# Differential attention in a diffusion step: q and k transposed unsplit, with high and low parts formed from the transposed tile

## The chip, the cores and the metric

The kernel runs on one core of a Trainium2 chip. The metric is the device time of one execution in microseconds (us); a kernel's time is the median of its runs. The engines are named as in the profile: PE (TensorE matmuls) and PEld (its weight loads), DVE (VectorE), ACT (ScalarE), POOL (GpSimd) and SP (SyncE, which issues most of the DMAs).

## The reference

One inference step of a two-layer model on 1024 latent and 128 context tokens of width 1024. Layer 0 mixes tokens by differential attention, layer 1 by pooling; each is followed by 16 experts. The change touches the attention alone. Per head (8 of them, each with two score maps of width 64 and values of width 128):

```python
qs, ks_, vs = project_qkv(hs, attn_wqkv[a])
qs = apply_axial_rope(qs, cos, sin)
ks_ = apply_axial_rope(ks_, cos, sin)
k_all = jnp.concatenate([ks_, kc], axis=1)
v_all = jnp.concatenate([vs, cache_v[:, a]], axis=1)
...
qb = (q * (d ** -0.5)).reshape(b, nb, Q_BLOCK, h, 2, d)
s = jnp.einsum('bqhcd,bkhcd->bhcqk', qi, k)
p = jax.nn.softmax(s, axis=-1)
a = p[:, :, 0] - lam * p[:, :, 1]
return jnp.einsum('bhqk,bkhe->bqhe', a, v)
```

The context tokens attend to themselves only, without rotary positions; `kc` and `cache_v` are 128 cached keys and values.

## The kernel before

Stages run one after the other, with a barrier between them: set-up and norm, attention, output projection with routing, experts of layer 0, pooling with routing, experts of layer 1, final norm. In `attention` a loop over 8 heads runs on PE, ACT and DVE, each with its own instruction list in a fixed, hand-written order; semaphores tie the three together. SP loads weights and stores results.

Numbers of full precision are split for the matmul into a high part (rounded to fp32r) and a low part (the rest). A head has two parts.

**The projection loop**, 8 tiles t of 128 latent tokens. PE: `qkv` (L652), 24 matmuls of 384 columns, then `turn(h, t)`, which transposes tile t-1's q and k (for t = 0 the cached keys `kc`). DVE in tile t: `low(t)` (L933), `rotate(t)` (L917, L923 twice, L926: rotary positions, PSUM to `rot`), `modulate(t)` (L943 twice; for t = 0 L944 twice), an unrelated matrix-vector product laid alongside. ACT in tile t: `values` (L782, V out of PSUM; it waits until DVE's L923 has read the same bank), `high(t+1)` (L796), in tiles 1 to 6 the issue of one weight DMA for `modulate` (L863), then `evac(t)` (L800 for q, L805 for k).

The split stands ahead of the transpose: `high` copies `rot` into `part` twice, rounded, `low` subtracts it, and PE turns the pieces so that the high part and the low part come out on different partition halves. A tile takes four transposes for q (L660: for each of the two maps, high above low and low above high) and two for k (L666). ACT then copies them out of PSUM into `qs` (scaled by 64 ** -0.5) and `kk`. The ninth tile, the context tokens, is projected in three pieces around the start of the scores; the first two pieces (18 matmuls) stand around `turn(h, 8)`.

**The score part**, 9 query tiles n in a software pipeline. PE: `scores` (L700), 6 matmuls of 384 columns for each of two maps, transposes of the probabilities (L714), product with V (L729). DVE: `row_max` (L950) for each map and `difference` (L957, L958, L961). ACT: `exp` (L826), copies of the transposed probabilities (L836), of the output (L893). The first `scores` wait for the last k of the loop (`qk_evac`). The context tile's split and transposes (`turn_ctx`) stand inside this pipeline, at n = 1 and n = 2.

Of the kernel before, what the change touches and what calls it, by code (L numbers as in the profile page):

```python
# [85 lines left out]
def rope_tables():  # L86
# [8 lines left out]
    both = lambda m: np.concatenate([m, m], axis=1).astype(np.float32)  # L95
# [23 lines left out]
def build(nc, a, out):  # L119

    with ExitStack() as ctx:
# [109 lines left out]
        ctab, at = sb("ctab", [P, LT, VD], att_at)  # L231
        stab, at = sb("stab", [P, LT, VD], at)
# [289 lines left out]
        def attention(hTh, hTl, off):  # L522
# [5 lines left out]
            with Stage() as st:  # L528
# [6 lines left out]
                qs, off = sb("qs", [P, 2, 2, N_TOK], off, F32R)  # L535
                kk, off = sb("kk", [P, 2, KEYS + N_CTX], off, F32R)
# [3 lines left out]
                part, off = sb("part", [P, 2, 4, 3, HD], off, F32R)  # L540
# [12 lines left out]
                for n in ("kc_in vc_in qkv_mm v_done rot_done rot_T qk_evac S_mm hi_ok lo_ok "  # L553
                          "mx_done exp_done comb_step a_done aT_mm PT_ok pv_mm o_evac wmA_used "
                          "modcol_mm modc_done rope_part w_hi w_lo wo_hi wo_lo").split():
                    S[n] = sem(st, "at_" + n)
# [9 lines left out]
                NR = TT + 2  # L566
# [73 lines left out]
                def _(pe):  # L640
# [16 lines left out]
                    def turn_q(src, b):  # L657
                        for s in range(2):
                            for m in range(2):
                                last = nc.tensor.transpose(bank[:, b, (2 * s + m) * P:(2 * s + m + 1) * P],  # L660
                                                           src[:, s, m * HD:(m + 2) * HD], ident[:])
                        return last

                    def turn_k(src, b):
                        for s in range(2):
                            last = nc.tensor.transpose(bank[:, b, s * P:(s + 1) * P], src[:, 2 + s, 0:2 * HD], ident[:])  # L666
                        return last

                    def parts(i):
                        return part[:, i % 2].rearrange("p i m d -> p i (m d)").bitcast(F32)  # L670
# [12 lines left out]
                    def turn_ctx(h, i):  # L683

                        if i == 0:
                            pe.wait_ge(S["lo_ok"], (TT + 1) * h + TT + 1)
                            turn_q(parts(TT), 7).then_inc(S["rot_T"], 1)
                        else:
                            pe.wait_ge(S["qk_evac"], NR * h + TT + 1)
                            turn_k(parts(TT), 7).then_inc(S["rot_T"], 1)  # L690

                    def scores(h, n, s):
                        if n:
                            pe.wait_ge(S["exp_done"], 2 * TT * h + 2 * n + s - 1)
                        elif s == 0:
                            pe.wait_ge(S["qk_evac"], NR * h + TT)
                        blocks = [(b, 384 * b, 384) for b in range(3)] if n < LAST else [(0, KEYS, N_CTX)]
                        for b, k0, width in blocks:
                            for m in range(2):
                                last = nc.tensor.matmul(bank[:, 3 * s + b, 0:width], qs[:, s, m, n * P:(n + 1) * P],  # L700
                                                        kk[:, s, k0:k0 + width], start=(m == 0), stop=(m == 1))
# [16 lines left out]
                    def times_v(h, n, first, stop):  # L718

                        if n == 0 and first == 0:  # L720
                            pe.wait_ge(S["vc_in"], 16 * h + 16)
                            pe.wait_ge(S["qk_evac"], NR * h + NR)
                        if first == 0:
                            pe.wait_ge(S["o_evac"], TT * h + n + 1)
                        tiles = range(LT + 1) if n < LAST else [LT + 1]
# [17 lines left out]
                    with pe.Fori(0, H) as h:  # L743
# [7 lines left out]
                        for n in range(TT + 2):  # L751
                            if n < TT:
                                scores(h, n, 0)
                            if n == 2:
                                turn_ctx(h, 1)
# [6 lines left out]
                            if n == 1:  # L762
                                turn_ctx(h, 0)
# [10 lines left out]
                def _(act):  # L774
# [10 lines left out]
                    def high(h, i):  # L785

                        if i == 0:
# [1449 lines left out]
```

## Time and profile before

| | |
|---|---|
| median of 3 runs | 3475.84 us (3475.18 to 3476.31) |
| profiled execution, its own time | 3477.22 us |
| its span | 3475.3 us |
| PE busy, PEld busy | 3212.8 us (92%), 3085.9 us (89%) |
| DVE busy | 1608.8 us (46%) |
| ACT busy | 792.8 us (23%) |
| POOL busy | 285.1 us (8%) |
| attention, from its first projection to its last product with V | 72.3 to 857.7 us |
| one head (second head: first matmul to that of the next) | 171.79 to 269.84 us, 98.05 us |

Busy shares are averages over seven stages with different limits: what a change in the attention is worth has to be read from rows of the attention. In the timeline a row is one instruction or several of the same kind in sequence; two rows of an engine overlap where the second starts before the first has drained, so an instruction's cost to the one behind it is the distance of the starts, not the duration.

### The profile page before, as it was taken

How to read it: one execution, taken by the hardware profiler on the slowest of the kernel's cores; microseconds unless marked ns; L12 is line 12 of the kernel's file. 1: busy time of each engine (PE TensorE's matmuls, PEld its weight loads, DVE VectorE, ACT ScalarE, POOL GpSimd, SP SyncE). 2: the span in 40 equal slices, each digit the busy share in tenths (PEclk: the TensorE clock that was granted, in tenths of full speed). 3: DMA queues.
4: the chain of work that ended last, by engine and by line, in shares of the span. 5: the costliest groups of instructions: out<-in, count | busy, mean ns of one | idle time of the engine just before them, and what ended most of it. 6: DMA issues, size and time to landing. Idle time of an engine off the chain costs nothing. (4 is left out here: it accounts for less than half of the span.)

```text
span 3475.3 us, 60609 instructions
## 1 busy us (share of the span) xinstructions
PE 3212.8 (92%) x24075; PEld 3085.9 (89%) x24075; DVE 1608.8 (46%) x2782; ACT 792.8 (23%) x1821; POOL 285.1 (8%) x398
## 2 busy tenths in 40 slices
PE   6999999998967999999999999739999999999995
PEld 3888889888857999999999999739999999999994
DVE  5666666667554344434433443663332332233232
ACT  3555555556210100010011001420001001100101
POOL 2000000000100110011001000300000100100011
PEclk8999999999978999999999999869999999999997
DMA  6011111112348788888888888458886887888673
GB/s 214 27 50 52 52 52 44 49 45 80 127 151 291 268 307 300 281 273 307 300 273 280 309 300 194 127 173 283 297 282 235 293 289 247 270 299 282 232 273 121
DMA packets 426852, 723.81 MB, mean 208 GB/s; under 512 B 22261, under 2 KB 346390, under 8 KB 426678
## 3 DMA queue, kind: packets, MB, share of 16 engines
q1 hardware_dynamic: 404308, 671.55, 55.8%
q0 software_dynamic: 15200, 38.94, 4.8%
q10 hardware_dynamic: 7298, 12.73, 1.3%
q8 instruction: 26, 0.43, 0.1%
q14 instruction: 20, 0.16, 0.0%
HBM read 674.91 MB, written 48.26 MB: 208 GB/s over the span
## 5 line engine op out<-in xcount | busy, mean ns | idle before, releaser
L1660 PE MATMUL bank<-ex_xT,ring 128*128 128x144 f32 x11264 | 1392.9, 287 | 15.8 <-issue 8.6
L1660 PEld LDWEIGHTS bank<-ex_xT,ring 128*128 128x128 f32 x11264 | 1386.1, 190 | 23.6 <-issue 23.5
L1677 PE MATMUL bank<-ex_hid,ring 128*128 128x144 f32 x5632 | 699.2, 286 | 0.0
L1677 PEld LDWEIGHTS bank<-ex_hid,ring 128*128 128x128 f32 x5632 | 692.7, 190 | 0.0
L1699 ACT ACTIVATE ex_ge<-bank 128x432 f32<-128x432 f32 (+1 forms) x128 | 64.1, 501 | 1296.2 <-PE bank L1660 1296.2
L1762 DVE RECIPROCAL ex_t<-ex_t 128x432 f32<-128x432 f32 (+1 forms) x128 | 336.4, 2628 | 4.5
L1761 DVE TENSOR_SCALAR ex_t<-ex_ge 128x432 f32<-128x432 f32 (+1 forms) x128 | 46.9, 366 | 609.4 <-ACT ex_ge L1699 609.4
L1707 ACT ACTIVATE ex_yT<-bank,modc 128x128 f32<-128x128 f32 x256 | 95.4, 373 | 766.8 <-PE bank L1677 766.8
L1781 DVE TENSOR_SCALAR ex_yeC<-bank,valC 128x128 f32<-128x128 f32 x32 | 11.2, 350 | 548.7 <-PE bank L1691 548.7
L950 DVE TENSOR_REDUCE nm<-bank 128x1 f32<-128x1152 f32 x144 | 176.5, 1235 | 72.3 <-PE bank L700 72.3
L652 PE MATMUL bank<-whh,hTh 128*128 128x384 f32 x576 | 200.9, 349 | 8.0 <-DVE whl L969 8.0
L700 PE MATMUL bank<-kk,qs 128*128 128x384 f32 (+1 forms) x800 | 172.8, 351 | 34.4 <-ACT P L826 34.4
L652 PE MATMUL bank<-whh,hTl 128*128 128x384 f32 x576 | 193.6, 336 | 0.0
L652 PE MATMUL bank<-whl,hTh 128*128 128x384 f32 x576 | 193.6, 336 | 0.0
L1606 POOL DMA_INDIRECT xres_lat<-ex_ye,ex_si x32 | 52.3, 1635 | 1702.6 <-ACT ex_ye L1713 1702.6
L700 PEld LDWEIGHTS bank<-kk,qs 128*128 128x128 f32 x800 | 133.3, 188 | 56.2 <-ACT P L826 54.3
L826 ACT ACTIVATE P<-bank,nm 128x1152 f32<-128x1152 f32 x128 | 156.2, 1221 | 56.2 <-DVE nm L950 56.2
L729 PE MATMUL bank<-V,PT 128*128 128x128 f32 x1168 | 152.6, 276 | 4.1 <-ACT PT L836 4.1
L729 PEld LDWEIGHTS bank<-V,PT 128*128 128x128 f32 x1168 | 143.8, 194 | 6.0 <-ACT PT L836 6.0
L1767 DVE TENSOR_TENSOR ex_hid<-ex_t,bank 128x432 f32<-128x432 f32 (+1 forms) x128 | 72.6, 567 | 157.1 <-PE bank L1660 157.1
L1749 DVE SCALAR_TENSOR_TENSOR ex_macc<-ex_wm,silu,ex_macc 128x384 f32<-128x384 f32 x224 | 128.3, 615 | 2.3
L652 PEld LDWEIGHTS bank<-whh,hTh 128*128 128x128 f32 x576 | 108.8, 189 | 9.5 <-DVE whl L969 8.3
(261 smaller groups left out, 3133.3 us busy)
## 6 DMA issues: line engine op xcount, KB each, us to landing
ring<-in_expert_w_gate SPq DMA_DIRECT2D x96, 1536.0 KB, 8.7
ring<-in_expert_w_up SPq DMA_DIRECT2D x96, 1536.0 KB, 12.3
ring<-in_expert_w_down SPq DMA_DIRECT2D x96, 1536.0 KB, 12.1
ring<-in_expert_w_gate SPq DMA_DIRECT2D x32, 1024.0 KB, 6.2
ring<-in_expert_w_up SPq DMA_DIRECT2D x32, 1024.0 KB, 8.7
ring<-in_expert_w_down SPq DMA_DIRECT2D x32, 1024.0 KB, 18.5
ex_wm<-in_w_mod SPq DMA_DIRECT2D x16, 1536.0 KB, 10.5
wraw<-in_attn_wqkv SPq DMA_DIRECT2D x64, 192.0 KB, 3.1
```

The lines of the kernel that those rows point to most:

```text
L652: last = nc.tensor.matmul(bank[:, 6 + t % 2, 0:3 * VD], x[:, c, t * P:(t + 1) * P], y[:, c], start=(n == 0), stop=(n == 3 * DC - 1))
L700: last = nc.tensor.matmul(bank[:, 3 * s + b, 0:width], qs[:, s, m, n * P:(n + 1) * P], kk[:, s, k0:k0 + width], start=(m == 0), stop=(m == 1))
L729: last = nc.tensor.matmul(bank[:, 7, 0:VD], PT[:, i * P:(i + 1) * P], V[:, j], start=(i == 0), stop=(i == len(tiles) - 1))
L826: nc.scalar.activation(dst[:, 0:KEYS].rearrange("p (b n) -> p b n", b=3), bank[:, 3 * s:3 * s + 3, 0:384], ACT.Exp, bias=nm[:, s:s + 1], a ...
L950: nc.vector.tensor_reduce(nm[:, s:s + 1], src, AX.XY if n < LAST else AX.X, ALU.max, negate=True).then_inc(S["mx_done"], 1)
L1660: last = nc.tensor.matmul(bank[:, banks[j % 2], f * CAP:(f + 1) * CAP], wv[:, c, f * P:(f + 1) * P], xT[:, c], start=(c == 0), stop=(c == ...
L1677: last = nc.tensor.matmul(bank[:, YB[m // 3], (m % 3) * CAP:(m % 3 + 1) * CAP], wv[:, q, m * P:(m + 1) * P], hid[:, f], start=(f == 0), st ...
L1699: nc.scalar.activation(ge[:, j % 2, 0:nf * CAP], bank[:, GB[j % 2], 0:nf * CAP], ACT.Exp, scale=-1.0).then_inc(S["exp_ok"], 1)
L1707: nc.scalar.activation(yT[:, m, 0:P], src[:, 0:P], ACT.Copy, scale=gate[:, 0:1])
L1749: last = (nc.vector.scalar_tensor_tensor(dst, wm[:, c], k, dst, ALU.mult, ALU.add) if c else nc.vector.tensor_scalar(dst, wm[:, c], k, Non ...
L1762: step.link(nc.vector.reciprocal(t2[:, 0:n], t1[:, 0:n]))
L1767: nc.vector.tensor_tensor(hid[:, PIECE0[j]:PIECE0[j] + nf].rearrange("p f s -> p (f s)"), t1[:, 0:n], bank[:, UB[j % 2], 0:n], ALU.mult).t ...
```

## The change

The transposes take `rot` as it is: one for q, one for k (`kc` alone in tile 0). Both land in one PSUM bank, with map 0 on partitions 0 to 63 and map 1 on 64 to 127. The split is made behind the transpose. ACT's `high` copies, for each map, q and k rounded to partitions 0 to 63 of a new tile `qk`, and q once more to partitions 64 to 127; DVE's `low` subtracts these copies from the PSUM tile and writes the difference to the opposite half. So in each tile ACT has four copies of 64 partitions where it had L796, L800 and L805, and DVE has four subtractions of 64 partitions where it had L933; PE has two transposes where it had six. `values` and the weight DMA now stand ahead of the whole of `high(t)` on ACT; on DVE `low(t)` stands behind `rotate(t)` and ahead of `modulate(t)`. The factor 64 ** -0.5 goes into the rotary tables (which double in size) and, for the context tile, into a multiply. `turn_ctx` is one step at n = 1, its `low` stands at n = 2. The cached keys move to the front of the key order. The scores wait for `lo_ok`.

```diff
@@ turn @@
-                        pe.wait_ge(S["lo_ok"], (TT + 1) * h + i + 1)
+                        if i:
+                            pe.wait_ge(S["rot_done"], TT * h + i)
+                        else:
+                            pe.wait_ge(S["kc_in"], 16 * h + 16)
                         if i >= 2:
-                            pe.wait_ge(S["qk_evac"], NR * h + i - 1)
+                            pe.wait_ge(S["lo_ok"], NR * h + i - 1)
...
                         if i:
-                            turn_q(parts(i), i % 2)
-                        turn_k(parts(i), 3 + i % 2).then_inc(S["rot_T"], 1)
+                            nc.tensor.transpose(bank[:, i % 2, 0:P], rot[:, (i - 1) % 2, 0:VD], ident[:])
+                        key = rot[:, (i - 1) % 2, VD:2 * VD] if i else kc[:]
+                        nc.tensor.transpose(bank[:, i % 2, P:2 * P], key, ident[:]).then_inc(S["rot_T"], 1)
@@ scores @@
-                            pe.wait_ge(S["qk_evac"], NR * h + TT)
+                            pe.wait_ge(S["lo_ok"], NR * h + TT)
...
@@ high, on ACT @@
-                        act.wait_ge(S["rot_done"], TT * h + i)
-                        if i >= 2:
-                            act.wait_ge(S["rot_T"], NR * h + i - 1)
-                        r = rot[:, (i - 1) % 2].rearrange("p (i d) -> p i d", d=HD).unsqueeze(2).to_broadcast([P, 4, 2, HD])
-                        nc.scalar.activation(part[:, i % 2, :, 0:3:2], r, ACT.Copy).then_inc(S["hi_ok"], 1)
+                        act.wait_ge(S["rot_T"], NR * h + i + 1)
+                        b = 7 if i == TT else i % 2
+                        for n in range(2):
+                            half = slice(n * HD, (n + 1) * HD)
+                            if i == 0:
+                                last = nc.scalar.activation(qk[0:HD, n, 1, 0:P], bank[half, b, P:2 * P], ACT.Copy)
+                                continue
+                            nc.scalar.activation(qk[0:HD, n, 0:2, i * P:(i + 1) * P],
+                                                 bank[half, b, 0:2 * P].rearrange("p (m n) -> p m n", m=2), ACT.Copy)
+                            last = nc.scalar.activation(qk[HD:2 * HD, n, 2, i * P:(i + 1) * P], bank[half, b, 0:P], ACT.Copy)
+                        last.then_inc(S["hi_ok"], 1)
@@ low, on DVE @@
-                        nc.vector.tensor_tensor(part[:, i % 2, lo:4, 1], src.rearrange("p (i d) -> p i d", d=HD),
-                                                part[:, i % 2, lo:4, 0].bitcast(F32), ALU.subtract).then_inc(S["lo_ok"], 1)
+                        for n in range(2):
...
+                            nc.vector.tensor_tensor(qk[HD:2 * HD, n, 0:2, i * P:(i + 1) * P],
+                                                    bank[half, b, 0:2 * P].rearrange("p (m n) -> p m n", m=2),
+                                                    qk[0:HD, n, 0:2, i * P:(i + 1) * P].bitcast(F32), ALU.subtract)
+                            last = nc.vector.tensor_tensor(qk[0:HD, n, 2, i * P:(i + 1) * P], bank[half, b, 0:P],
+                                                           qk[HD:2 * HD, n, 2, i * P:(i + 1) * P].bitcast(F32), ALU.subtract)
+                        last.then_inc(S["lo_ok"], 1)
@@ head, on ACT @@
                         for t in range(LT):
                             values(h, t)
-                            high(h, t + 1)
                             if 1 <= t < DC - 1:
...
-                            evac(h, t)
-                        evac(h, LT)
+                            high(h, t)
+                        high(h, LT)
@@ head, on DVE @@
                         for t in range(LT):
+                            rotate(h, t)
                             low(h, t)
-                            rotate(h, t)
                             modulate(h, t)
                         low(h, LT)
...
-                            if n == 1:
+                            if n == 2:
                                 low(h, TT)
                             if n:
                                 difference(h, n - 1)
```

How the instructions stand on ACT in one middle tile of the projection loop, before (V is the copy of the values, part the split of q and k, qs and kk the turned q and k, wmA the weights of `modulate`):

```order
L782 ACTIVATE V<-bank 128x128
L792 REGISTER_ALU
L796 ACTIVATE part<-rot 128x4x2x64
L863 ISA
L863 DMA wmA<-in_w_mod 128x512
L809 REGISTER_ALU
L800 ACTIVATE qs<-bank 128x4x128
L805 ACTIVATE kk<-bank 128x2x128
```

and the same tile with the change (lines of the changed kernel; qk holds high and low parts of both):

```order
L766 ACTIVATE V<-bank 128x128
L826 ISA
L826 DMA wmA<-in_w_mod 128x512
L771 REGISTER_ALU
L778 ACTIVATE qk<-bank 64x2x128
L780 ACTIVATE qk<-bank 64x128
L778 ACTIVATE qk<-bank 64x2x128
L780 ACTIVATE qk<-bank 64x128
```

The DMA issue moved ahead of everything that ACT does to q and k, and the work that the subtraction waits for now stands behind V.

On DVE, the same tile before (m are the two products of the rotation, acc the sum of `modulate`):

```order
L917 TENSOR_TENSOR m_654<-bank,ctab 128x256
L923 TENSOR_TENSOR m_655<-bank,stab 128x8x16 x2
L925 REGISTER_ALU
L926 TENSOR_TENSOR rot<-m_654,m_655 128x256
L943 SCALAR_TENSOR_TENSOR acc<-wmA,silu,acc 128x512 x2
L930 REGISTER_ALU
L933 TENSOR_TENSOR part<-rot,part 128x4x64
```

and with the change:

```order
L878 TENSOR_TENSOR m_652<-bank,ctab 128x256
L883 TENSOR_TENSOR m_653<-bank,stab 128x8x16 x2
L885 REGISTER_ALU
L886 TENSOR_TENSOR rot<-m_652,m_653 128x256
L890 REGISTER_ALU
L898 TENSOR_TENSOR qk<-bank,qk 64x2x128
L901 TENSOR_TENSOR qk<-bank,qk 64x128
L898 TENSOR_TENSOR qk<-bank,qk 64x2x128
L901 TENSOR_TENSOR qk<-bank,qk 64x128
L912 SCALAR_TENSOR_TENSOR acc<-wmA,silu,acc 128x512 x2
```

The subtractions moved from the end of the tile to a place between the rotation and `modulate`, and the wait for ACT (L890) moved with them.

## Rows read from the trace of the kernel before

**Rows 1.** Busy time by stretch, projection loop of one head (PE, PEld, DVE, ACT, POOL, clock).

```profile
171.50:210.00 38.50, 38.50 (x237) 38.05 (x237) 20.39 (x51) 12.30 (x29) 0.00 (x0) 1.00 0.35 99
```

**Rows 2.** Timeline of PE: one tile's transposes (start us, us, instruction).

```profile
185.32 0.60 PE L660 MATMUL bank<-ident,part 128*128 128x128 f32 x4
185.76 0.38 PE L666 MATMUL bank<-ident,part 128*128 128x128 f32 x2
```

**Rows 3.** Timeline of DVE: one tile of the loop, and the last tile's start.

```profile
180.69 0.42 DVE L917 TENSOR_TENSOR m<-bank,ctab 128x256 f32<-128x256 f32 x1 [1.91 <-PE bank L652]
181.03 0.48 DVE L923 TENSOR_TENSOR m<-bank,stab 128x128 f32<-128x128 f32 x2
...
181.89 1.41 DVE L943 SCALAR_TENSOR_TENSOR acc<-wmA,silu,acc 128x512 f32<-128x512 f32 x2
183.22 0.42 DVE L933 TENSOR_TENSOR part<-rot,part 128x256 fp32r<-128x256 f32 x1
...
209.71 0.42 DVE L917 TENSOR_TENSOR m<-bank,ctab 128x256 f32<-128x256 f32 x1 [1.91 <-PE bank L652]
```

**Rows 4.** Timeline of ACT: the same tile, with its DMA issue.

```profile
181.55 0.28 ACT L782 ACTIVATE V<-bank 128x128 f32<-128x128 f32 x1 [2.95 <-DVE m L923]
182.01 0.64 ACT L796 ACTIVATE part<-rot 128x512 fp32r<-128x512 f32 x1 [0.18 <-DVE rot L926]
182.15 0.34 ACTq L863 DMA_DIRECT2D wmA<-in_w_mod  x1
182.61 0.60 ACT L800 ACTIVATE qs<-bank 128x512 fp32r<-128x512 f32 x1
```

**Rows 5.** Timeline of ACT: copies of 128 and of 256 columns back to back.

```profile
219.84 0.27 ACT L782 ACTIVATE V<-bank 128x128 f32<-128x128 f32 x1
220.00 0.63 ACT L796 ACTIVATE part<-rot 128x512 fp32r<-128x512 f32 x1
...
226.07 0.37 ACT L805 ACTIVATE kk<-bank 128x256 fp32r<-128x256 f32 x1
226.34 0.60 ACT L836 ACTIVATE PT<-bank 128x512 f32<-128x512 f32 x1
```

**Rows 6.** Timeline of DVE, routing stage: a copy on partitions from 0, then from 32.

```profile
925.63 0.23 DVE L1447 TENSOR_SCALAR mx_ap<-mx_sm,mx_st 128x16 f32<-128x16 f32 x1
925.77 0.27 DVE L1454 COPY mx_af<-bank 16x128 f32<-16x128 f32 x1
...
983.49 0.23 DVE L1447 TENSOR_SCALAR mx_ap<-mx_sm,mx_st 128x16 f32<-128x16 f32 x1
983.75 0.28 DVE L1454 COPY mx_af<-bank 16x128 f32<-16x128 f32 x1
```

**Rows 7.** Timeline of PE: the first scores of the same head.

```profile
214.62 2.35 PE L700 MATMUL bank<-kk,qs 128*128 128x384 f32 x12
```

**Rows 8.** Timeline of DVE in the score part: the context tile's subtraction, and later slack.

```profile
221.36 0.41 DVE L933 TENSOR_TENSOR part<-rot,part 128x256 fp32r<-128x256 f32 x1
...
231.22 1.36 DVE L950 TENSOR_REDUCE nm<-bank 128x1 f32<-128x1152 f32 x1 [1.87 <-PE bank L700]
```

**Rows 9.** Timeline of PE and busy time by stretch: a stall at the routing's end.

```profile
1007.41 3.60 PE L1220 MATMUL bank<-mx_wrg,mx_h 128*128 128x16 f32 x16 [3.32 <-ACT mx_h L1333]
...
1008.00:1010.00 2.00, 2.00 (x12) 2.00 (x11) 0.00 (x0) 0.00 (x0) 0.00 (x0) 0.50 0.96 258
```

**Rows 10.** Timeline of PE: the first projection matmuls, behind a long stall.

```profile
72.74 0.52 PE L652 MATMUL bank<-whl,hTh 128*128 128x384 f32 x1
...
75.30 0.43 PE L652 MATMUL bank<-whh,hTh 128*128 128x384 f32 x1
75.57 0.34 PE L652 MATMUL bank<-whl,hTh 128*128 128x384 f32 x1
```

**Rows 11.** The second rotary table's load: SP's timeline, and its KB and us to landing.

```profile
47.79 0.66 SPq L344 DMA_DIRECT2D stab<-in_rope_sin  x1
...
stab<-in_rope_sin SPq DMA_DIRECT2D x1, 512.0 KB, 6.7
```

More of the change, by code:

```diff
@@ L94, in rope_tables @@
     sin = np.concatenate([-np.sin(row), np.sin(row), -np.sin(col), np.sin(col)], axis=1)
-    both = lambda m: np.concatenate([m, m], axis=1).astype(np.float32)
+    scale = np.float32(HD ** -0.5)
+    both = lambda m: np.concatenate([m * scale, m * scale, m, m], axis=1).astype(np.float32)
     return both(cos), both(sin)
@@ L699, in scores @@
                             for m in range(2):
-                                last = nc.tensor.matmul(bank[:, 3 * s + b, 0:width], qs[:, s, m, n * P:(n + 1) * P],
-                                                        kk[:, s, k0:k0 + width], start=(m == 0), stop=(m == 1))
+                                last = nc.tensor.matmul(bank[:, 3 * s + b, 0:width], qk[:, s, 2 * m, PAST + n * P:PAST + (n + 1) * P],
+                                                        qk[:, s, 1, k0:k0 + width], start=(m == 0), stop=(m == 1))
                         last.then_inc(S["S_mm"], 1)
@@ L721, in times_v @@
                             pe.wait_ge(S["vc_in"], 16 * h + 16)
-                            pe.wait_ge(S["qk_evac"], NR * h + NR)
+                            pe.wait_ge(S["lo_ok"], NR * h + NR)
                         if first == 0:
                             pe.wait_ge(S["o_evac"], TT * h + n + 1)
-                        tiles = range(LT + 1) if n < LAST else [LT + 1]
+                        tiles = [LT, *range(LT)] if n < LAST else [LT + 1]
                         for i, j in list(enumerate(tiles))[first:stop]:
@@ L928, in low @@
                     def low(h, i):
-                        dve.wait_ge(S["hi_ok"], (TT + 1) * h + i + 1)
-                        lo = 0 if i else 2
-                        src = rot[:, (i - 1) % 2] if i else kc[:]
-                        nc.vector.tensor_tensor(part[:, i % 2, lo:4, 1], src.rearrange("p (i d) -> p i d", d=HD),
-                                                part[:, i % 2, lo:4, 0].bitcast(F32), ALU.subtract).then_inc(S["lo_ok"], 1)
+                        dve.wait_ge(S["hi_ok"], NR * h + i + 1)
+                        b = 7 if i == TT else i % 2
+                        for n in range(2):
+                            half = slice(n * HD, (n + 1) * HD)
+                            if i == 0:
+                                last = nc.vector.tensor_tensor(qk[HD:2 * HD, n, 1, 0:P], bank[half, b, P:2 * P],
+                                                               qk[0:HD, n, 1, 0:P].bitcast(F32), ALU.subtract)
+                                continue
+                            nc.vector.tensor_tensor(qk[HD:2 * HD, n, 0:2, i * P:(i + 1) * P],
[4 more added lines that the diff above has]
+                        last.then_inc(S["lo_ok"], 1)
                     def modulate(h, c):
```

77 lines of the change are left out of this document (18 added, 59 removed).

## The prediction

> **What bounds the kernel now.** I read the busy time by stretch first, then the timelines of PE, DVE and ACT over one head, then the waits inside them. In the projection loop PE is never idle: 38.50 of 38.50 us, at a granted clock of 1.00, that is 2.4 GHz, while DVE is busy for 20.39 and ACT for 12.30 [rows 1]. So a tile there costs what PE takes: 4.84 us, from the first rotation product of tile 1 at 180.69 to that of tile 7 at 209.71, divided by 6 [rows 3]. DVE and ACT hide behind it: before each rotation DVE waits 1.91 us for PE [rows 3]. Six of PE's steps in a tile are transposes; four of them take from 185.32 to 185.76, so 0.11 us each [rows 2]. That is the part that the change attacks, and PE alone would show a gain. The question is whether the work that it gives to ACT and DVE still fits under a tile of PE.
>
> **What PE loses.** Four transposes fewer in each of tiles 1 to 8: 4 x 0.11 = 0.44 us. PE's own tile falls to 4.40 us. Everything below is measured against this number, because PE stays the bound only if DVE's tile is shorter.
>
> **DVE's tile after the change.** Before, the subtraction stood last in a tile and its input came from ACT while DVE did other work. Now it stands between the rotation and the matrix-vector product, and it waits for four copies on ACT, which wait behind V, which waits for this tile's rotation products. That closes a ring through both engines. Counted from a rotation's first product:
>
> - V starts 0.86 us later, at 181.55 against 180.69 [rows 3, 4].
> - The weight DMA now stands directly behind V. Its issue starts 0.14 after the copy ahead of it (182.15 against 182.01), takes 0.34, and the next copy starts 0.12 after its end: 0.60 from copy to copy [rows 4]. Before, this lay in PE's shadow.
> - Four copies: 256, 128, 256 and 128 columns. Back to back a 256-column copy costs 0.27 and one of 128 columns 0.16 [rows 5]; I take 0.27 + 0.17 + 0.27, and 0.28 for the last to drain, 0.99 in all. That they cover 64 partitions gives nothing back: on DVE a copy of 16 partitions and 128 columns takes 0.28, as a product of 128 partitions does (0.48 for two that start 0.20 apart) [rows 3, 6].
> - 0.04 for the semaphore, as from the end of the second product (181.03 + 0.48) to V [rows 3, 4].
> - Four subtractions. 256 columns cost 0.34 (180.69 to 181.03), 128 columns 0.20 (0.48 for two, 0.28 for one that drains) [rows 3, 6]. That is 1.08 if they overlap. But each writes the opposite partition half of the one ahead of it. In the routing stage the same copy follows the same instruction at a distance of 0.14 when it goes to partition 0 (925.63 to 925.77) and at 0.26 when it goes to partition 32 (983.49 to 983.75): changing the partitions costs the overlap, 0.12 us [rows 6]. Three changes inside the four and one towards the product make 0.48; total 1.56.
> - The product, 1.33 from 181.89 to 183.22 [rows 3]. The next rotation reads PSUM on partition 0 where the last read was on 64; no row shows an instruction between the two reads, so this costs between 0 and 0.12, and I take 0.12, as the nearest row changes its input in the same way [rows 6]. 1.45.
>
> Sum: 0.86 + 0.60 + 0.99 + 0.04 + 1.56 + 1.45 = 5.50 us. This is more than PE's 4.40, and more than the 4.84 of now. So the loop becomes bound by DVE and ACT, and PE waits about 1.1 us in each tile.
>
> The Trainium skill, page "VectorE: DVE Perf Modes", section "Two Vector instructions with no wait between them", states a rule that speaks against this change: a Vector instruction whose inputs or output start in another 32-partition group than the last ones of the same memory is held until all earlier ones have finished. The trace agrees for a change of input and output together, 0.26 against 0.14 [rows 6]; by the rule the step from the product to the next rotation is held too, and the tile is 5.50; with that one step free it would be 5.38.
>
> **Sum per head.** Tiles 1 to 6, first product to first product: 6 x (5.50 - 4.84) = +3.96. Tile 0 transposes only the cached keys, once instead of twice, and stays bound by PE: -0.11. Behind tile 7 there is no DMA: V at 0.86, copies at 1.03 to 2.02, subtractions from 2.06 to the product at 3.62, the last tile's subtractions from 5.07, drained 1.52 later at 6.59, scores at 6.63. Now they start 4.91 after that product (209.71 to 214.62) [rows 3, 7]: +1.72. In the score part the context tile's subtraction leaves its place ahead of the first `difference`, which saves one 256-column step, -0.34 [rows 3, 8]; its four successors stand one round later, ahead of 1.87 us in which DVE waits for PE [rows 8], and I cost their 1.5 us at nothing (uncovered: 1.5). Together +5.23.
>
> **The clock.** PE waits longer in front of the scores. The rotation of tile 7 is written 0.86 + 0.42 = 1.28 us after its first product [rows 3, 4, 8]; then come two transposes and six projection matmuls, the last of which ends at some 2.7, so PE idles for 3.9 us before the scores at 6.63. It idles ahead of those transposes as well: the twelve matmuls before them are done 3.6 us after the product of tile 6, which leaves 5.50 + 1.32 - 3.6 = 3.2. A stall of 3.32 us ended at 0.50, that is 1.2 GHz [rows 9]. Behind a stall, eight matmuls of 384 columns went at 0.32 each from 72.74 to 75.30 before they were faster [rows 10]; a fast one adds (2.35 - 0.34) / 11 = 0.18 to a row of them [rows 7, 10]. The six matmuls of the first scores then take 6 x 0.14 = 0.84 longer, on the path (first maximum, first exponential, second scores). I take +0.84; the ends are 0, if the clock holds, and 1.1, if all eight slow ones count. The 1.1 us waits inside a tile are a third of that stall, and I cost them no clock.
>
> Costed at nothing: the rotary tables are twice as large. The second is asked for at 47.79 and lands 6.7 us later [rows 11]; another 6.7 still ends before the first projection at 72.3. If that cover were gone, it would cost 6.7 once.
>
> Eight heads: 8 x (5.23 + 0.84) = +48.6. The profiled execution took 3477.2 us, 1.4 above the median of the runs; so 3525.8 on its scale, **3524** as a median.
>
> **The rivals.**
>
> - *ACT loses its overlap too.* Its copies change halves as DVE's do. All ACT rows here start at partition 0, so the cost is between 0 and three times 0.13 (the 0.11 that a copy drains beyond its step, with a little more), 0.39 a tile. I took 0, by ACT's own steps [rows 5]; the other end gives 7 x 0.39 x 8 = +22, **3547**.
> - *DVE keeps its overlap.* Against it stands the copy to partition 32 [rows 6]; for it, that the four subtractions lie on halves, not on 16 partitions. Then the tile is 5.50 - 5 x 0.12 = 4.90, the loop gains nothing (6 x 0.06 = +0.36), the scores come at 0.86 + 0.17 + 0.99 + 0.04 + 1.08 + 1.33 + 1.16 + 0.04 = 5.67, 0.76 later than now, and with -0.11, -0.34 and the clock's 0.84 a head is 1.5 longer: **3488**.
> - *Faster: PE stays the bound.* It decides at a DVE tile of 4.40. This needs no holding and the DMA issue off the path (4.90 less the 0.60 - 0.17 that the issue adds is 4.47, nearly there). The loop then gains 6 x 0.44 + 0.11 and the score part 0.34, the scores still come 0.76 later, -2.3 a head without a clock loss: **3457**. Against it speaks that ACT's next copy waited for the issue [rows 4].
> - *The change doesn't do what it says*: the order shows the two transposes and the four copies and subtractions on 64 partitions, so that falls away.
>
> **How the numbers follow.** My forecast 0.48, ACT's loss 0.27, no holding 0.13, PE-bound 0.06, and 0.06 for about the same time by parts that cancel. 0.2% (7 us) is about what a measurement of this kernel can tell from no change. Slower by more than that: 0.48 + 0.27 and most of 0.13, 0.86; within it 0.07; faster 0.07. The range runs from just below the no-holding case, 3486, to 3555, above ACT's loss with the context step uncovered; both outer cases belong to 8 in 10.
>
> **What would show it.** In the changed profile: PE with some 1.1 us of wait in each tile of the loop; rotation products 5.5 us apart; in DVE's timeline steps of about 0.46 and 0.32 between the subtractions, and a wait of some 1.2 us for ACT in front of them; V and the first copy 0.60 apart where a DMA issue stands between; the first scores 6.6 us behind the last product; half clock at the scores' start. Rotation products less than 4.8 us apart would make the forecast wrong, and so would a head at or below 98 us.

## The result, and the profile after

The changed kernel takes **3543.77 us** (median of 4 runs, 3543.02 to 3545.28), the kernel before, timed beside it, 3475.51: a ratio of 1.0197, with a 95% interval of 1.0179 to 1.0215. That is 68 us slower; 48 were forecast. The profiled execution has a span of 3541.2 us. Of its page, the busy time of the engines:

```profile
PE 3199.8 (90%) x23779; PEld 3070.3 (87%) x23779; DVE 1697.6 (48%) x3014; ACT 780.9 (22%) x1893; POOL 284.4 (8%) x398
```

PE's busy time is 13 us shorter than before (3212.8) and the kernel is slower all the same: what was lost is waiting. Busy time by stretch of the second head, for the loop from the rotation product of tile 1 to that of tile 7, then for the 2 us in which the clock falls, and for the stretch in which the first scores run (columns as in [rows 1]):

```profile
189.40:223.85 34.45, 29.40 (x170) 28.05 (x168) 24.48 (x60) 9.45 (x30) 0.00 (x0) 1.00 0.20 54
...
226.00:228.00 2.00, 0.94 (x5) 0.43 (x3) 1.69 (x5) 1.50 (x5) 0.00 (x0) 0.60 0.00 0
228.00:236.00 8.00, 5.31 (x17) 5.31 (x18) 4.99 (x8) 1.31 (x2) 0.00 (x0) 0.50 0.00 0
```

Six tiles take 34.45 us, 5.74 each, where they took 4.84; PE, never idle there before [rows 1], is idle for 5.05 of them. Behind the loop the granted clock is 0.50, that is 1.2 GHz. One tile on DVE (the changed kernel's L878 and L883 are the rotation products, L886 the rotation's sum, L898 and L901 the subtractions, L912 the matrix-vector product):

```profile
200.90 0.42 DVE L878 TENSOR_TENSOR m<-bank,ctab 128x256 f32<-128x256 f32 x1
...
203.70 0.42 DVE L898 TENSOR_TENSOR qk<-bank,qk 64x256 fp32r<-64x256 f32 x1 [1.52 <-ACT qk L780]
204.13 0.28 DVE L901 TENSOR_TENSOR qk<-bank,qk 64x128 fp32r<-64x128 f32 x1
204.43 0.43 DVE L898 TENSOR_TENSOR qk<-bank,qk 64x256 fp32r<-64x256 f32 x1
204.87 0.29 DVE L901 TENSOR_TENSOR qk<-bank,qk 64x128 fp32r<-64x128 f32 x1
205.19 1.42 DVE L912 SCALAR_TENSOR_TENSOR acc<-wmA,silu,acc 128x512 f32<-128x512 f32 x2
206.64 0.42 DVE L878 TENSOR_TENSOR m<-bank,ctab 128x256 f32<-128x256 f32 x1
```

The rotation product no longer waits for PE (no bracket; 1.91 us before [rows 3]); DVE waits 1.52 us for ACT instead, between rotation and subtractions. The same tile on ACT:

```profile
201.75 0.28 ACT L766 ACTIVATE V<-bank 128x128 f32<-128x128 f32 x1 [3.83 <-DVE m L883]
201.88 0.34 ACTq L826 DMA_DIRECT2D wmA<-in_w_mod  x1
202.33 0.38 ACT L778 ACTIVATE qk<-bank 64x256 fp32r<-64x256 f32 x1 [0.30 <-issue]
202.72 0.27 ACT L780 ACTIVATE qk<-bank 64x128 fp32r<-64x128 f32 x1
203.00 0.38 ACT L778 ACTIVATE qk<-bank 64x256 fp32r<-64x256 f32 x1
203.39 0.27 ACT L780 ACTIVATE qk<-bank 64x128 fp32r<-64x128 f32 x1
```

ACT in turn waits 3.83 us for DVE's rotation products. Neither engine is full and each waits for the other: that is the ring. PE's idle time isn't spread over all tiles. Its transposes need only the rotation of the tile before, so it is ahead of DVE at first and runs without a wait; this lead shrinks from tile to tile, and from 208.05 on PE waits ahead of each pair of transposes (1.03 us there). The waits behind that, up to the first scores:

```profile
213.78 0.32 PE L667 MATMUL bank<-ident,rot 128*128 128x128 f32 x1 [1.11 <-DVE rot L886]
219.53 0.32 PE L667 MATMUL bank<-ident,rot 128*128 128x128 f32 x1 [1.14 <-DVE rot L886]
225.26 0.33 PE L667 MATMUL bank<-ident,rot 128*128 128x128 f32 x1 [3.19 <-DVE rot L886]
230.69 4.21 PE L686 MATMUL bank<-qk 128*128 128x384 f32 x12 [3.75 <-DVE qk L901]
```

The twelve matmuls of the first scores take 4.21 us, against 2.35 [rows 7]. How long a head takes is read from the last instruction of a head on DVE; in the timeline of the changed kernel its first and seventh are

```profile
177.07 0.17 DVE L985 TENSOR_TENSOR modc<-bank,bmod 128x8 f32 x1 [0.70 <-PE bank L725]
...
817.29 0.17 DVE L985 TENSOR_TENSOR modc<-bank,bmod 128x8 f32 x1 [0.70 <-PE bank L725]
```

so (817.29 - 177.07) / 6 = 106.70 us a head. Before, the same instruction (L1016 there):

```profile
168.22 0.17 DVE L1016 TENSOR_TENSOR modc<-bank,bmod 128x8 f32 x1 [0.70 <-PE bank L739]
...
756.59 0.17 DVE L1016 TENSOR_TENSOR modc<-bank,bmod 128x8 f32 x1 [0.70 <-PE bank L739]
```

That is 98.06 a head. 8 x 8.64 = 69 us, and the same instruction of the last head starts at 928.84 against 860.56 before, 68.3 later: the whole loss lies in the heads of the attention.

### The profile page after: what moved, and what is told of

The parts are those of the page before. It is cut to its first block and busy times, and to the rows that moved or that the text cites. A ratio compares the mean times of both kernels' runs of the same rounds, so it can differ in the third digit from the quotient of the medians.

```text
span 3541.2 us, 60115 instructions
## 1 busy us (share of the span) xinstructions
PE 3199.8 (90%) x23779; PEld 3070.3 (87%) x23779; DVE 1697.6 (48%) x3014; ACT 780.9 (22%) x1893; POOL 284.4 (8%) x398
## 5 line engine op out<-in xcount | busy, mean ns | idle before, releaser
L686 PE MATMUL bank<-qk 128*128 128x384 f32 (+1 forms) x800 | 186.7, 372 | 68.4 <-ACT P L791 41.3
L686 PEld LDWEIGHTS bank<-qk 128*128 128x128 f32 x800 | 147.2, 205 | 90.4 <-ACT P L791 59.7
```

Of the source, the lines that this page charges most:

```text
L686: last = nc.tensor.matmul(bank[:, 3 * s + b, 0:width], qk[:, s, 2 * m, PAST + n * P:PAST + (n + 1) * P], qk[:, s, 1, k0:k0 + width], start ...
```

## The experiments

My theory was the ring: rotation on DVE, V, DMA issue and copies on ACT, subtractions and product on DVE, next rotation. It says that any edit that shortens this path helps, whichever engine it is on, until PE's 4.40 us are reached. The rivals were: the amount of work on DVE or ACT sets the tile; the steps are set by what the instructions read, not by the partition halves; and the clock costs nothing. Each kernel below is the changed kernel with the edit shown (for e7 and e8, which build on e1, the edit against e1). In the table a tile is the distance of two rotation products in the second head, and a head that of its last instruction on DVE from the one before, the mean over heads two to seven (to six for e8).

| edit | us (median) | ratio to before, interval | tile | us a head |
|---|---|---|---|---|
| the change | 3543.8 | 1.0179 to 1.0215 | 5.74 | 106.70 |
| e1 product first | 3465.9 | 0.9958 to 0.9981 | 4.41 | 96.6 |
| e2 DMA issue behind | 3526.2 | 1.0123 to 1.0157 | 5.33 | 104.2 |
| e3 no change of half | 3487.7 | 1.0021 to 1.0044 | 4.85 | 99.5 |
| e4 PE kept busy | 3536.3 | 1.0153 to 1.0187 | 5.74 | 105.47 |
| e5 one change at a time | 3539.3 | 1.0167 to 1.0198 | 5.62 | 105.6 |
| e6 = e1 + e2 | 3465.5 | 0.9961 to 0.9982 | 4.41 | 96.7 |
| e7 = e1 + PE kept busy | 3463.0 | 0.9948 to 0.9976 | 4.41 | 96.20 |
| e8 = e1 + shorter end | 3456.6 | 0.9929 to 0.9956 | 4.41 | 95.28 |
| e9 copies ahead of V | 3468.5 | 0.9970 to 0.9989 | 4.41 | 96.9 |

**e1: DVE's product ahead of its subtractions.**

```diff
 rotate(h, t)
-low(h, t)
 modulate(h, t)
+low(h, t)
```

> In the loop DVE's matrix-vector product stands ahead of the four subtractions instead of behind them; nothing else differs from the changed kernel. My theory: the loop is slow because of a ring, rotation on DVE, V, DMA issue and four copies on ACT, four subtractions and the product on DVE, next rotation, 5.74 us round, in which DVE waits some 1.5 us for ACT. With the product ahead of the subtractions that wait is filled by the product's 1.3 us, the ring is 1.3 us shorter, so about 4.4 us, which is what PE needs: PE waits next to nothing in tiles 2 to 7, the first scores start some 5.4 us behind the last rotation product instead of 6.8. Per head 6 x 1.3 + 1.4 = 9 us less than the changed kernel, 8 heads 74: about 3465 us, level with or a little under the kernel before. Rival (no ring: the sum of the work on DVE or ACT, or the clock, sets the tile): the order of the product on DVE changes nothing, 5.7 us a tile and 3544.

Measured: 3465.9 us, 78 less than the changed kernel and 11 less than the kernel before. In DVE's timeline of e1 two rotation products in sequence, and between them where the wait for ACT has gone:

```profile
184.73 0.42 DVE L878 TENSOR_TENSOR m<-bank,ctab 128x256 f32<-128x256 f32 x1
...
185.92 1.41 DVE L912 SCALAR_TENSOR_TENSOR acc<-wmA,silu,acc 128x512 f32<-128x512 f32 x2
187.53 0.42 DVE L898 TENSOR_TENSOR qk<-bank,qk 64x256 fp32r<-64x256 f32 x1 [0.20 <-ACT qk L780]
...
189.14 0.42 DVE L878 TENSOR_TENSOR m<-bank,ctab 128x256 f32<-128x256 f32 x1
```

The product fills the wait, 0.20 us of which is left, and the tile is 4.41. By stretch, PE from the product of tile 1 to that of tile 7:

```profile
180.31:206.79 26.48, 26.48 (x159) 26.29 (x157) 23.95 (x60) 9.48 (x30) 0.00 (x0) 1.00 0.26 71
```

PE is busy for all 26.48 us. The work is the same as in the changed kernel, instruction by instruction; its order on one engine was worth 78 us. So the amount of work isn't the cause.

**e2: the DMA issue behind ACT's copies.**

```diff
+high(h, t)
 if 1 <= t < DC - 1:
     act.dma_start(wmA[...])
-high(h, t)
```

> In the loop ACT's four copies stand ahead of the issue of the weight DMA instead of behind it. The weight transfer is asked for some 1.4 us later. My theory: the issue is on the ring. The step from V to the first copy falls from 0.59 to the 0.17 that it has in tile 7, where no DMA stands, so tiles 1 to 6 go from 5.74 to 5.3 us: 6 x 0.42 x 8 = 20 us less than the changed kernel, 3524. Rival (the issue is hidden because ACT waits for PE's transposes there): no change, 3544. A third outcome, slower than 3544, if the later transfer makes the product wait.

Measured: 3526.2, tile 5.33 (rotation products at 194.35 and 199.68), 2 us from the theory's number. In ACT's timeline of e2:

```profile
195.21 0.28 ACT L766 ACTIVATE V<-bank 128x128 f32<-128x128 f32 x1 [3.83 <-DVE m L883]
195.38 0.36 ACT L778 ACTIVATE qk<-bank 64x256 fp32r<-64x256 f32 x1
195.53 0.34 ACTq L827 DMA_DIRECT2D wmA<-in_w_mod  x1
195.76 0.27 ACT L780 ACTIVATE qk<-bank 64x128 fp32r<-64x128 f32 x1
```

V to the first copy is 0.17 us. The issue starts while the first copy runs, although it stands behind all four in the program, and delays none of them. So the weights are asked for hardly later than in the changed kernel (0.32 us behind V, against 0.13), not 1.4 us later as expected.

**e3: the same copies and subtractions without a change of partitions.** Both cover all 128 partitions and the subtractions are made in place.

```diff
-nc.scalar.activation(qk[0:HD, n, 0:2, ...], bank[half, ...], ACT.Copy)
-last = nc.scalar.activation(qk[HD:2 * HD, n, 2, ...], bank[half, ...], ACT.Copy)
+nc.scalar.activation(qk[:, n, 0:2, ...], bank[:, ...], ACT.Copy)
+last = nc.scalar.activation(qk[:, n, 2, ...], bank[:, ...], ACT.Copy)
...
-nc.vector.tensor_tensor(qk[HD:2 * HD, n, 0:2, ...], bank[half, ...], qk[0:HD, n, 0:2, ...], ALU.subtract)
+nc.vector.tensor_tensor(qk[:, n, 0:2, ...], bank[:, ...], qk[:, n, 0:2, ...], ALU.subtract)
```

> The copies and the subtractions cover all 128 partitions, in the same number and with the same columns, and subtract in place, so that none of them starts in another partition half than the one ahead of it. Left out: the scores are formed of the low parts alone, the high parts being overwritten. My theory: each change of half costs the overlap with the instruction ahead, on both engines. Steps between the subtractions then fall from 0.43 / 0.29 / 0.44 / 0.33 to about 0.34 / 0.20 / 0.34 / 0.20, those between the copies from 0.39 / 0.28 / 0.39 to 0.27 / 0.17 / 0.27, and the product to the next rotation from 1.45 to 1.33: a tile of 5.74 falls by 0.36 + 0.34 + 0.12, to 4.9. 6 x 0.8 + 0.8 behind the loop, 8 heads: about 45 us less, 3500. Rival (the steps are set by what the instructions read and write, PSUM to a tile, and not by the halves): the same steps, 5.74 and 3544.

Measured: 3487.7, where 3500 was expected; tile 4.85. In ACT's timeline of e3, one tile's copies:

```profile
195.64 0.38 ACT L777 ACTIVATE qk<-bank 128x256 fp32r<-128x256 f32 x1 [0.30 <-issue]
195.92 0.27 ACT L779 ACTIVATE qk<-bank 128x128 fp32r<-128x128 f32 x1
196.08 0.39 ACT L777 ACTIVATE qk<-bank 128x256 fp32r<-128x256 f32 x1
196.34 0.30 ACT L779 ACTIVATE qk<-bank 128x128 fp32r<-128x128 f32 x1
```

and in DVE's timeline of e3 the first subtractions of the same tile:

```profile
196.67 0.42 DVE L896 TENSOR_TENSOR qk<-bank,qk 128x256 fp32r<-128x256 f32 x1 [1.19 <-ACT qk L779]
197.01 0.28 DVE L899 TENSOR_TENSOR qk<-bank,qk 128x128 fp32r<-128x128 f32 x1
197.21 0.41 DVE L896 TENSOR_TENSOR qk<-bank,qk 128x256 fp32r<-128x256 f32 x1
```

Twice the partitions and nearly the same duration of each instruction, but ACT's starts lie 0.28 / 0.16 / 0.26 apart instead of 0.39 / 0.28 / 0.39, DVE's 0.34 / 0.20 instead of 0.43 / 0.30. It is the change of partitions that costs the overlap, on both engines, about 0.1 us each time; copying half the partitions gains nothing. (e3 also doubles the partitions. That 64 partitions alone don't cost the overlap on ACT is in the fence of e2: a copy of 64 partitions that starts on the same half as V follows it after 0.17 us.) The tile is still above PE's 4.40, so without these losses the ring would still have bound the loop: they make up 0.89 of the 1.34 us by which the change's tile exceeds 4.40. Of the 12 us that the expectation missed, the tile makes about 4 (0.89 instead of 0.8) and the start of the scores 3 (5.63 us behind the last rotation product, so 1.21 earlier than in the changed kernel, instead of 0.8); the rest was not traced.

**e4: PE kept busy at the loop's end.**

```diff
+warm(16)
 turn(h, LT)
 qkv(h, LAST, *CUTS)
+warm(20)
...
+def warm(n):
+    for _ in range(n):
+        nc.tensor.matmul(bank[:, 2, 0:3 * VD], hTh[:, 0, 0:P], whh[:, 0], start=True, stop=True)
```

> Sixteen extra matmuls of 384 columns stand on PE ahead of the last transposes of the loop and twenty ahead of the first scores, into a bank that nobody reads there; they only keep PE busy while it would wait. My theory: PE's waits of 3.2 and 3.75 us lower the granted clock from 2.4 to 1.2 GHz, and the first scores take 4.2 us for twelve matmuls instead of 2.35, which is on the path. With PE busy the clock stays at 1.00, the twelve take 2.35 again, and a head is 1.2 to 1.8 us shorter: 9 to 14 us less than the changed kernel, 3530 to 3535. Rival (what the clock costs lies in the shade of DVE and ACT): no change, or slower by what the extra matmuls overrun, up to 0.5 us a head, 3548.

Measured: 3536.3, 7.5 less than the changed kernel; predicted were 9 to 14. The first scores of the second head, in PE's timeline of e4, take as long as before the change:

```profile
229.87 2.37 PE L690 MATMUL bank<-qk 128*128 128x384 f32 x12 [0.46 <-DVE qk L907]
```

They have not moved (6.84 us behind the last rotation product in both, at 229.87 and 223.03 here), and a head is 105.47 us instead of 106.70. So the clock costs 1.23 us a head, 9.8 in all. At the end of the attention stage e4 is 9.6 us ahead, and 2.7 of it are gone by the end of the span. Most of that goes in the next stage, again by the clock: in the first 36 us behind the attention the granted clock is 0.95 in the changed kernel and 0.86 in e4, as it was in the kernel before, and the work that follows stands 2.4 us later. So what the edit gained in the heads is as forecast, and the time of the whole kernel misses the forecast by what it lost behind them.

**e5: one change of half at a time.**

```diff
 for n in range(2):
     nc.scalar.activation(qk[0:HD, n, 0:2, ...], bank[half, ...], ACT.Copy)
+for n in (1, 0) if i else ():
+    half = slice(n * HD, (n + 1) * HD)
     last = nc.scalar.activation(qk[HD:2 * HD, n, 2, ...], bank[half, ...], ACT.Copy)
...
     nc.vector.tensor_tensor(qk[HD:2 * HD, n, 0:2, ...], bank[half, ...], qk[0:HD, n, 0:2, ...], ALU.subtract)
+for n in (1, 0) if i else ():
+    half = slice(n * HD, (n + 1) * HD)
     last = nc.vector.tensor_tensor(qk[0:HD, n, 2, ...], bank[half, ...], qk[HD:2 * HD, n, 2, ...], ALU.subtract)
```

> The changed kernel with its four copies, and its four subtractions, in another order: both 256-column ones first, then the two 128-column ones with the second map ahead of the first. From one to the next then only the input's half changes, then only the output's, then only the input's. My theory: either change alone costs the overlap, on ACT as on DVE. Steps stay at 0.39 / 0.39 / 0.28 between the copies and 0.43 / 0.43 / 0.29 between the subtractions, the tile at 5.74 us, the kernel at 3544. Rival (on ACT only a change of the output's half costs it, a change of the input's alone is free): two of ACT's three steps fall by 0.11, a tile by 0.22, 7 tiles and 8 heads: 3532.

Measured: 3539.3, between the two. In ACT's timeline of e5 the four copies of one tile:

```profile
200.61 0.77 ACT L778 ACTIVATE qk<-bank 64x256 fp32r<-64x256 f32 x2 [0.30 <-issue]
201.39 0.55 ACT L782 ACTIVATE qk<-bank 64x128 fp32r<-64x128 f32 x2
```

ACT gained nothing: the two copies of 256 columns take 0.78 to the start of the third, 0.39 each, and from the first copy's start to the first subtraction's (201.98) it is 1.37 us, as in the changed kernel (203.70 - 202.33). A change of the input's half alone costs it the overlap too. The tile is 0.12 shorter in a place that I had not thought of, in DVE's timeline of e5:

```profile
203.47 1.41 DVE L916 SCALAR_TENSOR_TENSOR acc<-wmA,silu,acc 128x512 f32<-128x512 f32 x2
204.81 0.41 DVE L880 TENSOR_TENSOR m<-bank,ctab 128x256 f32<-128x256 f32 x1
```

Product to next rotation is 1.34 here, 1.45 in the changed kernel (205.19 to 206.64). In between stand only two instructions that read no PSUM. In e5 the last read of PSUM ahead of them was on partitions 0 to 63, in the changed kernel on 64 to 127. In e3, where every read of PSUM starts on partition 0, the step is 1.32 (197.74 to 199.06). So the hold that the prediction chose for this step is there, and what counts is where PSUM was last read, here with two instructions in between. The Trainium skill's page "VectorE: DVE Perf Modes", section "Two Vector instructions with no wait between them", states this for Vector instructions: it compares with the last instruction that read the same memory. These two traces agree, 1.45 against 1.34.

**e6: e1 and e2 together**, both diffs as above.

> Both of the reorderings that helped, together: DVE's product ahead of its subtractions, and ACT's copies ahead of the issue of the weight DMA. My theory: with the product first PE is the bound (4.41 us a tile, PE busy all the time), so the 0.42 us of the issue, worth 18 us where the ring was the bound, are worth nothing: 3466, as with the product first alone. Rival (ring and PE share the tile): up to 0.2 us a tile less, 3456.

Measured: 3465.5 against 3465.9. The same edit that was worth 17.5 us on the ring is worth nothing where PE is the bound: it only moves DVE's slack, from 0.20 us in front of the subtractions in e1 to a wait for PE in front of the rotation, in DVE's timeline of e6:

```profile
187.70 0.42 DVE L878 TENSOR_TENSOR m<-bank,ctab 128x256 f32<-128x256 f32 x1 [0.32 <-PE bank L651]
```

**e7: e1, and ten matmuls ahead of the first scores.**

```diff
 qkv(h, LAST, *CUTS)
+warm(10)
```

> The kernel with the product first, and ten extra matmuls of 384 columns on PE ahead of the first scores, into a bank that nobody reads there. There PE still waits 2.08 us, and behind that wait the granted clock is 0.5 to 0.6 in some heads and 1.00 in others; heads with full clock take 96.2 to 96.3 us, the others 96.8 to 97.2. My theory: these differ by the clock alone. With PE busy 1.75 of the 2.08 us every head takes some 96.25, 0.35 less in the mean, 8 heads: 3463. Rival (the heads differ for another reason, such as a late weight transfer): no change, 3466, or 2 us slower where the extra matmuls overrun.

Measured: 3463.0. The medians of e1 and e7 are closer than their intervals can part, but the heads are not: in e1 they take from 96.2 to 97.2 us, in e7 each takes 96.2. In PE's timeline of e1, the wait that the extra matmuls fill:

```profile
212.44 2.35 PE L686 MATMUL bank<-qk 128*128 128x384 f32 x12 [2.08 <-DVE qk L901]
```

The wait is 2.08 us in every head of e1. The clock behind it is 1.00 in the second head and 0.60 in the third, in the busy times by stretch of e1:

```profile
210.00:214.00 4.00, 1.92 (x12) 1.60 (x11) 2.50 (x8) 0.66 (x3) 0.00 (x0) 1.00 0.00 0
...
310.00:314.00 4.00, 4.00 (x17) 4.00 (x16) 3.07 (x4) 1.85 (x3) 0.00 (x0) 0.60 0.00 0
```

Of heads two to seven it falls in the third, fourth and sixth, and these are the ones that take 96.8 to 97.2 us; the others take 96.2 to 96.3.

**e8: e1 with a shorter end of the loop.** ACT signals each pair of copies, and the last product stands behind the last subtractions.

```diff
-    last = nc.scalar.activation(qk[HD:2 * HD, n, 2, ...], bank[half, ...], ACT.Copy)
-last.then_inc(S["hi_ok"], 1)
+    nc.scalar.activation(qk[HD:2 * HD, n, 2, ...], bank[half, ...], ACT.Copy).then_inc(S["hi_ok"], 1)
...
-dve.wait_ge(S["hi_ok"], NR * h + i + 1)
+dve.wait_ge(S["hi_ok"], 2 * NR * h + 2 * i + n + 1)
...
-modulate(h, t)
+if t < LT - 1:
+    modulate(h, t)
 low(h, t)
 low(h, LT)
+modulate(h, LT - 1)
```

> The kernel with the product first, and two edits for the end of the loop: ACT signals each pair of copies by itself, so that DVE's first two subtractions start while ACT makes the other two copies; and in the last tile the product stands behind the last four subtractions instead of ahead of the tile's own. My theory: at the end of the loop PE waits for DVE's subtractions (2.08 us), which wait for ACT. They then end one pair (0.72 us) behind ACT's last copy instead of two, and are not behind the product: the first scores start 4.7 us behind the last rotation product instead of 5.65, and the product fits under the first scores, where DVE waits 1.4 us. PE's wait falls to some 1.1 us and the clock holds: 0.95 + 0.35 a head, 8 heads: about 3456. Rival (the product now stands in front of the first maximum, or ACT and DVE hinder each other in one PSUM bank): nothing gained, 3466.

Measured: 3456.6, the best of all, 20 us faster than the kernel before. The first scores stand at 210.35, 4.76 us behind the last rotation product (205.59), and in PE's timeline of e8:

```profile
210.35 2.35 PE L686 MATMUL bank<-qk 128*128 128x384 f32 x12 [1.20 <-DVE qk L900]
```

The product fits between the subtractions and the first maximum, in DVE's timeline of e8:

```profile
210.33 1.42 DVE L911 SCALAR_TENSOR_TENSOR acc<-wmA,silu,acc 128x512 f32<-128x512 f32 x2
211.77 2.62 DVE L918 TENSOR_REDUCE nm<-bank 128x1 f32<-128x1152 f32 x2
```

PE waits 1.20 us, the clock holds (the first scores take 2.35 to 2.37 us in all eight heads), a head is 95.28 us. The two edits were not run apart, so what each of them gave is not shown.

**e9: the copies ahead of V on ACT**, with DVE in the changed kernel's order.

```diff
 for t in range(LT):
+    high(h, t)
     values(h, t)
     if 1 <= t < DC - 1:
         act.dma_start(wmA[...])
-    high(h, t)
```

> The changed kernel with one exchange on ACT in the loop: the four copies of a tile stand ahead of its V instead of behind V and the DMA issue. DVE keeps the changed kernel's order. My theory: the ring is closed by V, which waits for this tile's rotation products; the copies themselves need only the rotation of the tile before. Ahead of V they run while DVE still rotates, DVE finds them done, and its own tile is 0.86 + 0.42 of rotation, 1.5 of subtractions and 1.45 of product, 4.2 to 4.3 us, under PE's 4.40. So the loop is bound by PE again, 4.4 us a tile. At its end nothing is gained: the last tile's four subtractions still wait for the product, PE still waits some 3 us before the first scores and loses its clock. Per head 6 x 1.33 less, and 0.2 to 0.6 less at the end: 8 to 8.6, times 8: 3475 to 3480, level with the kernel before. Rival (the ring is not closed by V but by the amount of work): 5.74 us a tile and 3544; a partial one: copies too late by PE's own transposes, 4.75 us a tile, 3500.

Measured: 3468.5, better than the 3475 to 3480 expected. The ring, opened at another place and on another engine, is gone in the same way: rotation products at 190.06 and 194.47, 4.41 apart. ACT's copies now wait for PE's transposes, in ACT's timeline of e9:

```profile
190.16 0.38 ACT L778 ACTIVATE qk<-bank 64x256 fp32r<-64x256 f32 x1 [2.77 <-PE bank L669]
```

What I had wrong is the end of the loop, twice. The first scores start 5.93 us behind the last rotation product instead of 6.84, 0.91 earlier, where I had allowed 0.2 to 0.6 for the whole end; and behind PE's wait, which is 2.48 us and not 3, the clock fell in some heads and not in others (0.65, then 0.50 in the second head, 1.00 in the third), where I had let every head pay.

## Why the prediction was right, and where it was short

Direction, range and mechanism held: the loop is bound by DVE and ACT instead of PE. In one term, ACT's overlap, not the forecast but the first rival came true, and the measured time is nearer to that rival's than to the forecast's. That the rival's total fits so well is in part luck: of its 22 us ACT's loss gave some 14, and 7 come from terms that it had no part in (the clock and the score part, below). The tile's sum, term by term, from the two fences of one tile above:

| term | forecast | measured |
|---|---|---|
| rotation product to V | 0.86 | 0.85 |
| V to the first copy, DMA issue between | 0.60 | 0.58 |
| four copies, with the semaphore | 0.99 + 0.04 | 1.37 |
| four subtractions | 1.56 | 1.49 |
| product, to the next rotation | 1.45 | 1.45 |
| tile | 5.50 | 5.74 |

- **The term that was too small** is the four copies on ACT, "I take 0.27 + 0.17 + 0.27, and 0.28 for the last to drain, 0.99 in all". I took ACT's loss of overlap as 0, from ACT's own rows, all of which started at partition 0 [rows 5]; it is 0.34, near the other end, 0.39, that the first rival named. e3 and e5 show that the halves cause it. It makes 0.24 a tile, net of subtractions 0.07 cheaper than forecast, and 6 x 0.24 x 8 = 12 us: more than half of the 20 that were missing.
- **Behind the loop**: 6.84 us from the last rotation product to the scores, forecast 6.63, which is ACT again (1.10 us of DVE's wait).
- **The clock**: 1.23 us a head by e4, forecast 0.84. I priced six slow matmuls; in the second head the clock stayed at 0.50 for all twelve (4.21 us), so that the second map's scores came late as well: 8 x 0.39 = 3 us. It fell, in that head, behind the wait ahead of the last transposes, 3.19 us (forecast 3.2), and before that of 3.75, while the six projection matmuls ran. That the 3.2 fits so well is in part luck: the tile is 0.24 longer than forecast, and the twelve matmuls ahead end 3.96 us behind the product of tile 6, not 3.6. The waits of 1.1 us inside the loop cost no clock, as forecast (1.00 from 189.40 to 223.85).
- **The score part**: forecast -0.34 a head. What a head lost beyond the loop (5.43, forecast 3.96), tile 0 (-0.13, forecast -0.11), the scores' start (1.93) and the clock is 8.64 - 5.43 + 0.13 - 1.93 - 1.23 = +0.18. So 0.5 a head was wrong, 4 us. The context tile's four subtractions, in DVE's timeline of the changed kernel:

```profile
243.72 0.42 DVE L898 TENSOR_TENSOR qk<-bank,qk 64x256 fp32r<-64x256 f32 x1
...
247.12 1.36 DVE L919 TENSOR_REDUCE nm<-bank 128x1 f32<-128x1152 f32 x1
```

The slack that I let cover them [rows 8] stands behind the maximum of the same round, and they stand ahead of it. That maximum (247.12) is late, and ACT's exponential waits 0.40 us for it. What this costs can be read where the clock doesn't interfere, from the kernel before and e4. The fourth maximum (the first of the two in each first row) and the ninth, in DVE's timeline of the kernel before:

```profile
223.47 2.62 DVE L950 TENSOR_REDUCE nm<-bank 128x1 f32<-128x1152 f32 x2
...
237.00 1.36 DVE L950 TENSOR_REDUCE nm<-bank 128x1 f32<-128x1152 f32 x1 [1.37 <-PE bank L700]
```

and in DVE's timeline of e4:

```profile
238.53 2.61 DVE L925 TENSOR_REDUCE nm<-bank 128x1 f32<-128x1152 f32 x2
...
252.42 1.36 DVE L925 TENSOR_REDUCE nm<-bank 128x1 f32<-128x1152 f32 x1 [1.67 <-PE bank L690]
```

Counted from the first scores (214.62 and 229.87) the fourth maximum starts at 8.85 before and 8.66 in e4, the ninth at 22.38 and 22.55. So by the fourth maximum 0.19 is saved, where the subtraction that left its place was to save 0.34, and between the two maxima, where the four subtractions stand, 0.36 is lost: together the 0.5. No run took the four subtractions away, so that they are what costs the 0.36 is read from the order, not shown.

- **The cases**: that DVE keeps its overlap is refuted by the steps of 0.43 and 0.29 and by e3. That PE stays the bound was said to need "no holding and the DMA issue off the path"; it came true in e1, e6, e7, e8 and e9 with the holding in place, by another order. I had named only prices as the way to it, not an exchange of two lines.
- **What was to show it**: V to copy 0.60 (0.58) and half clock are there as said. PE's waits of 1.1 us are there, but not in each tile: only at the last three pairs of transposes inside the loop, because the prediction left out that PE starts with a lead. DVE's wait for ACT is 1.52, not 1.2, by ACT's term.
- **Costed at nothing**: the larger rotary tables cost nothing that can be seen; the first head's product of tile 1 starts at 82.95, before at 82.64.
- **Two slips of arithmetic**: the first rival's sum gives 3546, not 3547, and with the context step uncovered (8 x 1.5 = 12) it comes to 3558, so the upper end of the range, 3555, does not lie above it. Neither bears on the result.

## What to carry to other kernels

Before work is moved from an engine that is full to two that have slack, draw the path from each engine's instruction to the other's and back: a ring through two half-empty engines can bind harder than the full one did. If it does, look first at what stands in the ring without belonging to it (here the product, the V copy and the DMA issue): moving the product into the wait cost nothing and turned 68 us lost into 11 won, and 20 with a shorter end of the loop; moving the DMA issue alone gave back 18 of the 68. And price a split by partition halves by the instruction, not by the partition.

## What was not expected of the hardware

- ACT loses about 0.11 us of overlap when the partitions of its input or output start in another half than those of the copy ahead: 0.39 and 0.28 between starts against 0.28 and 0.16.
- A DMA issue on ACT holds what is behind it in the program (0.58 from V to copy against 0.17) and nothing that is ahead of it; it starts before the copies ahead of it have. In the last head of the changed kernel the issue starts together with V (847.13), the first copy follows at 847.52, 0.39 behind, and a tile is 5.55.
- The same wait of PE can be followed by either clock: behind 2.08 us in e1 it stayed at 1.00 in the second head and fell in the third. In the second head of the changed kernel it fell behind the wait of 3.19 us, before that of 3.75 had begun; behind 1.20 us in e8 the scores took the full-clock 2.35 us.
